# Hybrid decoder layer: the expert loop with all weights split, wider column blocks, a third of the residuals on GpSimd, a padded bias, and a gather that skips empty places

## The chip, the cores and the metric

One core of one Trainium2 chip runs the whole program. The metric is the device time of one execution in microseconds (us). Engines are called by the names of the profile: PE (TensorE's matmuls), PEld (its weight loads), DVE (VectorE), ACT (ScalarE), POOL (GpSimd), SP (SyncE, which issues DMAs here). SBUF is the on-chip memory, PSUM the accumulator memory of eight banks (`ps[:, bank, :]`), HBM the memory of the chip.

## The reference

One decoder layer on 512 tokens of width 1024, float32. After an attention branch and a convolution branch comes the mixture of experts, and then a gated input embedding. The change touches the experts, and in them:

```python
logits = xt @ w_router + b_router                 # 512 x 32
top_val, top_idx = lax.top_k(logits, 4)
gates = softmax(top_val)
# the 2048 (token, expert) pairs are sorted by expert and padded to blocks of 128 rows
def expert_block(e, rows):
    gu = xt[rows] @ w_gu[e] + b_gu[e]             # 128 x 2048
    gate = minimum(gu[:, ::2], 7.0)
    lin = clip(gu[:, 1::2], -7.0, 7.0)
    glu = gate * sigmoid(gate * 1.702)
    return ((lin + 1.0) * glu) @ w_down[e] + b_down[e]   # 128 x 1024
# each row is weighted by its gate and added to its token
```

An expert has 1024 x 2048 weights for gate and up (8.39 MB) and 1024 x 1024 for down (4.19 MB).

## The kernel before, in words

Everything ahead of the experts is called the dense stage here (to about 515 us), and what follows them (the input embedding) the last stage. The expert loop runs over blocks of 128 rows. In this run there are 35 blocks for 32 experts; each engine runs its own loop over them, and semaphores order them.

**Number format.** A float32 product is made from two halves of each operand. For a weight piece of 128 x 1024, ACT copies it from the ring to `w_hi`, which rounds it to fp32r (line 872, `hi`), and DVE subtracts, `w_lo = raw - w_hi` (line 1228, `lo`, "the residual"). PE then makes three matmuls, x_hi by w_hi, x_lo by w_hi and x_hi by w_lo ("split"). A matmul whose operands are plain float32 is called unsplit; it takes two records in the profile.

**Weights.** SP loads six chunks of 2 MB for an expert into the six slots of `ring` (lines 490 to 498). Chunks 0 to 3 are gate-up, each all eight k-tiles by 512 columns, so each run in HBM has 2 KB; chunks 4 and 5 are down, each four k-tiles by 1024 columns. A slot is loaded again, for the next expert, when its last residual is made (`lo_ready`) in the expert's last block, the sixth when its matmuls are done (`down_done`).

**A block.** 20 pieces are split: 16 of gate-up and the first four k-tiles of down. They pass through five buffers, and piece p is copied by ACT once piece p-5 has been used (`piece_used`). Gate-up goes in four chunks of 512 columns: 24 split matmuls, then one matmul that adds the bias (lines 1614 to 1616), `sel_c` by `bgu_parts`, both on 64 rows. After each chunk DVE makes gate, lin, their product and `h_tok` (lines 1262 to 1276, 128 x 256), ACT the sigmoid (903), and PE turns `h_tok` (`turn_h`, 1592). The first half of h is split (878 and 1233), the second stays float32 in `hT`. The second half of down is made unsplit by `down_whole` (1571) at the start of the next block; ahead of the first block it runs once for nothing (its rows get gate 0 and go to spare rows), and the last one stands behind the loop (1644). ACT then scales the result by the gate (`results_out`, 849), and POOL adds the rows to `sum_rows` by an indirect DMA (`scatter_before`, 596).

**x.** POOL gathers the 128 rows of the next block from `u_rows` by an indirect DMA once this block's x is turned (614 to 620). A place without a token reads row 0 there, since its entry in `from_tab` is 0; its result goes to a spare row. PE turns x into banks 4 and 5 (`turn_x`, 1551), ACT copies `x_hi` (886), DVE makes `x_lo` (1243).

The order of the work is written out by hand in each engine's loop. POOL makes no residual in the loop; it makes them in the dense stage (557), where it also adds convolution taps (550) while DVE multiplies and adds others (1011), and DVE combines the branches in lines 1088 to 1090.

Of the kernel before, what the change touches and what calls it, by code (L numbers as in the profile page):

```python
# [5 lines left out]
F32 = mybir.dt.float32  # L6
# [7 lines left out]
P = 128  # L14
# [4 lines left out]
BT = P  # L19


def trunk_layer(nc, x, p, g_mix, w_in, lambda_q1, lambda_k1, lambda_q2, lambda_k2, g_subln,
# [27 lines left out]
    NB, PW, PC = 5, 1024, 4096 // 1024  # L50
    KP = KD // PC
# [42 lines left out]
    with ExitStack() as ctx:  # L94
# [12 lines left out]
        with ExitStack() as first_use:  # L107
            def shared(name, w):
# [94 lines left out]
        sel_tab = sb("sel_tab", [2 * E, MAXB])  # L203
        sel_c = sb("sel_c", [2 * E, P], F32R)
# [41 lines left out]
        from_tab = sb("from_tab", [BT, MAXB], I32)  # L246
# [122 lines left out]
        dve_block = sem("dve_block")  # L369
# [4 lines left out]
        passed = {"pe": sem("pe_passed"), "pool": sem("pool_passed")}  # L374
# [60 lines left out]
        GUC = 4  # L435
        NPB = (SLOTS - 1) * PC
# [4 lines left out]
        def expert_chunk(e, c):  # L441
            if c < GUC:
                return w_gu_v[:, bass.ds(e, 1), :, c * 512:(c + 1) * 512].rearrange("q e k n -> q (e k) n")
            c -= GUC
            return w_dn_v[:, bass.ds(e, 1), c * 4:(c + 1) * 4, :].rearrange("q e k n -> q (e k) n")

        def chunk_slot(c):
            return flat(ring[:, c, :], 8 if c < GUC else 4)

        @block.sync  # L450
        def _(sp):
# [38 lines left out]
            with sp.Fori(1, E) as e:  # L490
                first = sp.value_load(starti[0:1, bass.ds(e, 1)], min_val=1, max_val=MAXB - 1)
                for c in range(SLOTS):

                    if c < SLOTS - 1:
                        sp.wait_ge(lo_ready, first * NPB + (c + 1) * PC)
                    else:
                        sp.wait_ge(down_done, first + 1)
                    sp.dma_start(chunk_slot(c), expert_chunk(e, c)).then_inc(ring_in[c], 16)
            total = sp.value_load(starti[0:1, E:E + 1], min_val=1, max_val=MAXB - 1)
            for c in range(2):  # L500
                sp.wait_ge(lo_ready, total * NPB + (c + 1) * PC)
                sp.dma_start(flat(ring[:, c, :], KD), cols(w_pg_v, c)).then_inc(ring_in[c], 16)
            sp.wait_ge(lo_ready, total * NPB + 3 * PC)
# [12 lines left out]
        def _(pool):  # L516
# [37 lines left out]
            for n_piece in range(len(pieces)):  # L554
# [10 lines left out]
                if n_piece == 19:  # L565
                    for j in LATE_TAPS:
# [15 lines left out]
                                         in_offset=bass.IndirectOffsetOnAxis(ap=from_c[:, 0:1], axis=0))\  # L582
# [5 lines left out]
            nc.gpsimd.tensor_copy(sel_c[:, :], sel_tab[:, 0:1].to_broadcast([2 * E, P])).then_inc(sel_ready, 1)  # L588
# [7 lines left out]
            def scatter_before(b):  # L596
# [14 lines left out]
            with pool.Fori(0, total) as b:  # L611

                pool.wait_ge(gathered, (b + 1) * 16)
                pool.wait_ge(x_turned, b + 1)
                nc.gpsimd.tensor_copy(from_c[:, :], from_tab[:, bass.ds(b + 1, 1)]).then_inc(from_ready, 1)
                pool.wait_ge(from_ready, b + 1)
                nc.gpsimd.sem_inc(passed["pool"], 1)
                nc.gpsimd.indirect_dma_start(out=xg, out_offset=None, in_=u_rows[:, :],
                                             in_offset=bass.IndirectOffsetOnAxis(ap=from_c[:, 0:1], axis=0))\
                    .then_inc(gathered, 16)  # L620
                scatter_before(b)

                pool.wait_ge(gu_done, b * GUC + GUC)
                nc.gpsimd.tensor_copy(sel_c[:, :], sel_tab[:, bass.ds(b + 1, 1)].to_broadcast([2 * E, P]))\  # L624
                    .then_inc(sel_ready, 1)
# [3 lines left out]
            pool.wait_ge(gathered, (total + 1) * 16)  # L629

        @block.scalar
        def _(act):
# [214 lines left out]
            nc.scalar.activation(bgu_parts, bgu, ACT.Copy).then_inc(bgu_hi, 1)  # L847

            def results_out(b):
# [4 lines left out]
                act.wait_ge(down_done, b + 1)  # L854
# [5 lines left out]
            act.wait_ge(ring_in[SLOTS - 1], (uses[SLOTS - 1] + 1) * 16)  # L860
            nc.scalar.sem_inc(down_in, 1)
            with act.Fori(0, E) as e:
                first = act.value_load(starti[0:1, bass.ds(e, 1)], min_val=0, max_val=MAXB - 1)
                end = act.value_load(starti[0:1, bass.ds(e + 1, 1)], min_val=1, max_val=MAXB - 1)
                with act.Fori(first, end) as b:
                    def hi(p):

                        c = p // PC
                        if p % PC == 0:
                            act.wait_ge(ring_in[c], (e + (uses[c] + 1)) * 16)  # L870
                        act.wait_ge(piece_used, b * NPB + (p + 1))
                        nc.scalar.activation(w_hi[p % NB], ring[:, c, p % PC * PW:(p % PC + 1) * PW], ACT.Copy)\  # L872
                            .then_inc(hi_ready, 1)

                    def h_out(c):
                        act.wait_ge(h_turned, b * GUC + (c + 3))
                        out, ready = (h_hi, h_hi_ready) if c < 2 else (hT, hT_ready)
# [10 lines left out]
                    for p in range(NB):  # L888
                        hi(p)
# [817 lines left out]
```

## Time and profile before

| what | value |
|---|---|
| median of 3 runs | 1955.38 us (1953.04 to 1956.81) |
| profiled execution, its span | 1956.4 us |
| expert loop, first gate-up to last down matmul | 522.17 to 1864.00 us |
| PE, DVE, ACT, POOL busy over the span | 1818.6, 1379.5, 1149.0, 290.2 us |
| HBM read, written | 464.02 MB, 26.21 MB |

The profile is one execution. The page gives no time of that execution other than its span; the span is 1.0 us over the median. Times in the timeline count from the span's start. The end of a matmul is modelled, so what one costs is read from the distance of starts. The slices of the page are 48.9 us each; the loop fills slices 11 to 38.

### The profile page before, as it was taken

The numbers are of one execution on the slowest core, as the hardware profiler recorded it, in microseconds if no ns is written. First come the engines' busy times: TensorE is split into PE (matmuls) and PEld (weight loads), VectorE is DVE, ScalarE is ACT, GpSimd is POOL, SyncE is SP. The second block draws the span as 40 slices with busy tenths as digits, with TensorE's granted clock in tenths as the row PEclk, the third lists the DMA queues.
The fourth block names the chain that finished last, engine by engine and source line by source line (L and its number), as shares of the span: only waits on it lengthen the run. The fifth ranks groups of instructions, "written<-read, shape, count | busy, mean of one in ns | idle before, by whom it ended". The sixth has DMA issues, their size and how long they took to land.

```text
span 1956.4 us, 24381 instructions
## 1 busy us (share of the span) xinstructions
PE 1818.6 (93%) x7296; PEld 1299.2 (66%) x7296; DVE 1379.5 (71%) x1805; ACT 1149.0 (59%) x1532; POOL 290.2 (15%) x321
## 2 busy tenths in 40 slices
PE   6982789997799999999999999999999999999977
PEld 5861468843577777677767767776777777677746
DVE  2599752213687887788788878877887888788743
ACT  3442532211477776777677677767776776777652
POOL 2682124400100100010110001010001100010000
PEclk9995889998899999999999999999999999999989
DMA  7220002264589999995899679489999999999811
GB/s 276 98 86 0 1 0 86 86 229 161 174 315 364 343 354 364 351 330 169 319 351 349 228 247 331 151 318 348 352 362 366 344 354 361 358 341 363 303 54 43
DMA packets 198944, 490.59 MB, mean 251 GB/s; under 512 B 6660, under 2 KB 7300, under 8 KB 198854
## 3 DMA queue, kind: packets, MB, share of 16 engines
q1 hardware_dynamic: 186630, 445.02, 62.3%
q0 software_dynamic: 11712, 43.00, 8.3%
q10 hardware_dynamic: 576, 2.23, 0.4%
q8 instruction: 16, 0.26, 0.1%
q14 instruction: 10, 0.08, 0.0%
HBM read 464.02 MB, written 26.21 MB: 251 GB/s over the span
## 4 chain that ended last, share of the span: by engine, by line
PE 87%; DVE 5%; issue 5%; ACT 2%; DMA 1%; DVEq 0%; POOL 0%; SPq 0%; POOLq 0%; ACTq 0%
PE ps L1321 82%; PE ps L1592 2%; PE ps L1553 2%; DVE R L1011 1%; DVE mx L1028 0%; PE ps L1330 0%; DMA X<-in_x 0%; ACT ringr L917 0%; DVE nrl L1037 0%; DMA R<-u_rows,from_c 0%; DVE X L975 0%; DVEq L1007 0%; DVE ps L1024 0%; DVE X L1066 0%; DVE R L1038 0%
## 5 line engine op out<-in xcount | busy, mean ns | idle before, releaser
L1228 DVE TENSOR_TENSOR UTr<-ring,R2r 128x1024 fp32r<-128x1024 f32 x560 | 675.7, 1219 | 197.1 <-ACT R2r L872 187.9
L1321 PE MATMUL ps<-R2r,R4r 128*128 128x512 f32 x2030 | 670.0, 403 | 0.0
L872 ACT ACTIVATE R2r<-ring 128x1024 fp32r<-128x1024 f32 x560 | 582.1, 1058 | 111.2 <-PE ps L1321 109.4
L1321 PE MATMUL ps<-UTr,R4r 128*128 128x512 f32 x1120 | 437.0, 390 | 0.0
L1321 PEld LDWEIGHTS ps<-R2r,R4r 128*128 128x128 f32 x2030 | 376.2, 188 | 86.3 <-issue 16.7
L1321 PE MATMUL ps<-ring,R 128*128 128x512 f32 x704 | 310.2, 595 | 2.3 <-DVE R L1090 2.3
L1321 PEld LDWEIGHTS ps<-UTr,R4r 128*128 128x128 f32 x1120 | 210.2, 188 | 45.3
L1321 PEld LDWEIGHTS ps<-ring,R 128*128 128x128 f32 x704 | 133.8, 190 | 156.9 <-issue 151.4
L1321 PE MATMUL ps<-R1r,R4r 128*128 128x512 f32 x770 | 213.1, 395 | 0.0
L1228 DVE TENSOR_TENSOR R1r<-ring,R1r 128x1024 fp32r<-128x1024 f32 x140 | 170.7, 1219 | 0.0
L1321 PEld LDWEIGHTS ps<-R1r,R4r 128*128 128x128 f32 x770 | 141.8, 188 | 36.9 <-issue 8.6
L872 ACT ACTIVATE R1r<-ring 128x1024 fp32r<-128x1024 f32 x140 | 148.2, 1059 | 20.0 <-PE ps L1321 18.8
L557 POOL TENSOR_TENSOR ringr<-ring,ringr 128x1024 fp32r<-128x1024 f32 (+1 forms) x52 | 112.8, 2178 | 180.4 <-ACT ringr L678 180.4
L1321 PE MATMUL ps<-UTr,ringr 128*128 128x512 f32 x512 | 125.1, 398 | 6.1 <-POOL ringr L557 6.1
L624 POOL CAST sel_c<-sel_tab 64x128 fp32r x35 | 10.1, 288 | 728.2 <-PE ps L1321 728.2
L1321 PEld LDWEIGHTS ps<-UTr,ringr 128*128 128x128 f32 x512 | 97.6, 192 | 28.9 <-issue 8.4
L606 POOL DMA_INDIRECT sum_rows<-R,to_c x36 | 58.0, 1610 | 333.2 <-ACT R L856 333.2
L1262 DVE TENSOR_SCALAR X<-ps 128x256 f32<-128x256 f32 x140 | 58.6, 418 | 66.1 <-PE ps L1321 66.1
L1011 DVE SCALAR_TENSOR_TENSOR R<-R,cvec 128x512 f32<-128x512 f32 x90 | 101.9, 1205 | 0.0
L903 ACT ACTIVATE X<-X 128x256 f32<-128x256 f32 x140 | 58.5, 418 | 73.3 <-DVE X L1262 73.3
L1321 PE MATMUL ps<-ringr 128*128 128x512 f32 x352 | 91.5, 389 | 0.0
L678 ACT ACTIVATE ringr<-ring 128x1024 fp32r<-128x1024 f32 (+1 forms) x52 | 47.1, 923 | 70.9 <-PE ps L1321 70.9
(236 smaller groups left out, 1767.5 us busy)
## 6 DMA issues: line engine op xcount, KB each, us to landing
ring<-in_w_gate_up SPq DMA_DIRECT2D x128, 2048.0 KB, 14.7
ring<-in_w_down SPq DMA_DIRECT2D x64, 2048.0 KB, 10.0
ring<-in_w_in SPq DMA_DIRECT2D x9, 2048.0 KB, 9.5
ring<-in_w_o SPq DMA_DIRECT2D x2, 2048.0 KB, 8.5
ring<-in_w_ple_gate SPq DMA_DIRECT2D x2, 2048.0 KB, 15.9
X<-in_x SPq DMA_DIRECT2D x4, 512.0 KB, 6.7
ring<-in_w_attn_out SPq DMA_DIRECT2D x1, 2048.0 KB, 7.6
ring<-in_w_conv_out SPq DMA_DIRECT2D x1, 2048.0 KB, 7.7
```

The costliest lines, as they stand in the source:

```text
L557: last = nc.gpsimd.tensor_tensor(flat(d_lo[n_piece % 2][:, to], k), w, flat(d_hi[n_piece % 2][:, to], k).bitcast(F32), ALU.subtract)
L606: nc.gpsimd.indirect_dma_start(out=sum_rows[:, :], out_offset=bass.IndirectOffsetOnAxis(ap=to_c[:, 0:1], axis=0), in_=y_sb, in_offset=None ...
L624: nc.gpsimd.tensor_copy(sel_c[:, :], sel_tab[:, bass.ds(b + 1, 1)].to_broadcast([2 * E, P]))\
L678: last = nc.scalar.activation(flat(d_hi[n % 2][:, to], k), w, ACT.Copy)
L872: nc.scalar.activation(w_hi[p % NB], ring[:, c, p % PC * PW:(p % PC + 1) * PW], ACT.Copy)\
L903: nc.scalar.activation(sig_b[:, c % 2], gate_b[:, c % 2], ACT.Sigmoid, scale=ALPHA)\
L1011: nc.vector.scalar_tensor_tensor(conv[:, t, :], z[:, t, bass.ds(j, S)], cvec[:, t, bass.ds(j, 1)], conv[:, t, :], ALU.mult, ALU.add).then_ ...
L1228: nc.vector.tensor_tensor(w_lo[p % NB], ring[:, c, p % PC * PW:(p % PC + 1) * PW], w_hi[p % NB].bitcast(F32), ALU.subtract).then_inc(lo_re ...
L1262: nc.vector.tensor_scalar(gate_b[:, o], g2[:, 0, :], LIMIT, None, ALU.min)\
L1321: return nc.tensor.matmul(o, a, b, start=start, stop=stop, **kw)
L1553: last = nc.tensor.transpose(ps[:, 4 + k // 4, (k % 4) * BT:(k % 4 + 1) * BT], xg[:, k * P:(k + 1) * P], ident[:, :])
L1592: last = nc.tensor.transpose(ps[:, 2 + c % 2, k * BT:(k + 1) * BT], h_tok[:, c % 2, k * P:(k + 1) * P], ident[:, :])
```

## The change

The expert loop is written anew on all engines; the dense stage and the last stage stay.

- All 24 pieces of a block are split, six chunks of four pieces. `down_whole`, `hT`, `down_in` and `down_done` are gone. `NB` is 6 buffers instead of 5.
- A gate-up chunk is now four k-tiles by 1024 columns, so each run in HBM has 4 KB. Gate-up goes in two halves of 1024 columns (two PSUM banks each), and the activation work is done on 128 x 512 twice in a block.
- The residuals of pieces 2, 5, 8, ... 23 are made by POOL, the other sixteen by DVE (`by_pool`). Whoever waits for a piece waits on the engine that makes it (`lo_wait`), and SP for both.
- The bias matmul runs on 128 rows: `sel_tab`, `sel_c` and `bgu_parts` are padded with zeros; POOL clears 64 x 2048 of `bgu_parts` once ahead of the loop.
- x is turned into banks 0 and 1. `x_hi` and `x_lo` of the next block are made at the end of the block before, and the gather runs one block further ahead. `from_tab` holds for a place without a token an index of 512 or more, and the indirect DMA leaves such rows out (`bounds_check=S - 1`); what stands in `xg` then is older rows.
- Result of a block: `results_out` waits for `piece_used` in place of `down_done`. On POOL the scatter stands between residuals 8 and 11, the gather behind residual 23.

```diff
-    NB, PW, PC = 5, 1024, 4096 // 1024
-    KP = KD // PC
+    NB, PW, PC = 6, 1024, 4
...
-        bgu_parts = R2r[0:2 * E, 4096:6144]
-        w_hi = [R2r[:, i * PW:(i + 1) * PW] for i in range(4)] + [R1r[:, 0:PW]]
-        w_lo = [UTr[:, i * PW:(i + 1) * PW] for i in range(4)] + [R1r[:, PW:2 * PW]]
-        gate_b, lin_b, sig_b, lg_b, h_tok = (X[:, 512 * i:512 * (i + 1)].rearrange("p (b n) -> p b n", b=2)
-                                             for i in range(5))
+        bgu_parts = R2r[:, 4096:6144]
+        w_hi = [R2r[:, i * PW:(i + 1) * PW] for i in range(4)] + [R1r[:, 0:PW], R1r[:, 2 * PW:3 * PW]]
+        w_lo = [UTr[:, i * PW:(i + 1) * PW] for i in range(4)] + [R1r[:, PW:2 * PW], R1r[:, 3 * PW:4 * PW]]
+        gate_b, lin_b, sig_b, h_tok = (X[:, 512 * i:512 * (i + 1)] for i in range(4))
...
-        GUC = 4
-        NPB = (SLOTS - 1) * PC
+        GUH = 2
+        NPB = SLOTS * PC
+        GUP = 2 * GUH * PC
         assert NPB % NB == 0
         w_gu_v = w_gate_up.rearrange("l e (k q) n -> q (l e) k n", q=P)
         w_dn_v = w_down.rearrange("l e (k q) n -> q (l e) k n", q=P)
         def expert_chunk(e, c):
-            if c < GUC:
-                return w_gu_v[:, bass.ds(e, 1), :, c * 512:(c + 1) * 512].rearrange("q e k n -> q (e k) n")
-            c -= GUC
+            if c < 2 * GUH:
+                return w_gu_v[:, bass.ds(e, 1), c % 2 * 4:(c % 2 + 1) * 4, c // 2 * 1024:(c // 2 + 1) * 1024]\
+                    .rearrange("q e k n -> q (e k) n")
+            c -= 2 * GUH
             return w_dn_v[:, bass.ds(e, 1), c * 4:(c + 1) * 4, :].rearrange("q e k n -> q (e k) n")
         def chunk_slot(c):
-            return flat(ring[:, c, :], 8 if c < GUC else 4)
+            return flat(ring[:, c, :], PC)
+        def raw_piece(p):
+            return ring[:, p // PC, p % PC * PW:(p % PC + 1) * PW]
+        def by_pool(p):
+            return p % 3 == 2
+        def split_before(p):
+            return sum(not by_pool(q) for q in range(p)), sum(by_pool(q) for q in range(p))
+        ND, NP = split_before(NPB)
+        def lo_wait(eng, b, p):
+            d, g = split_before(p + 1)
+            if by_pool(p):
+                eng.wait_ge(pool_lo_ready, b * NP + (NP + g))
+            else:
+                eng.wait_ge(lo_ready, b * ND + (ND + d))
...
-                    if c < SLOTS - 1:
-                        sp.wait_ge(lo_ready, first * NPB + (c + 1) * PC)
-                    else:
-                        sp.wait_ge(down_done, first + 1)
+                    d, g = split_before((c + 1) * PC)
+                    sp.wait_ge(lo_ready, first * ND + d)
+                    nc.sync.sem_inc(passed["sp"], 1)
+                    sp.wait_ge(pool_lo_ready, first * NP + g)
...
+            nc.gpsimd.memset(bgu_parts[2 * E:P, :].bitcast(F32), 0.0).then_inc(zeros_ready, 1)
+            pool.wait_ge(zeros_ready, 1)
+            nc.gpsimd.tensor_copy(sel_c[:, :], sel_tab[:, 0:1].to_broadcast([P, P])).then_inc(sel_ready, 1)
...
+                def lo(p):
+                    pool.wait_ge(hi_ready, b * NPB + (p + 1))
+                    nc.gpsimd.tensor_tensor(w_lo[p % NB], raw_piece(p), w_hi[p % NB].bitcast(F32), ALU.subtract)\
+                        .then_inc(pool_lo_ready, 1)
+                lo(2)
+                columns(b)
+                lo(5)
+                lo(8)
+                scatter_before(b)
+                lo(11)
+                lo(14)
+                lo(17)
+                pool.wait_ge(gu_done, b * GUH + GUH)
+                nc.gpsimd.tensor_copy(sel_c[:, :], sel_tab[:, bass.ds(b + 1, 1)].to_broadcast([P, P]))\
+                    .then_inc(sel_ready, 1)
+                lo(20)
+                lo(23)
+                pool.wait_ge(gathered, (b + 2) * 16)
+                pool.wait_ge(x_turned, b + 2)
+                nc.gpsimd.tensor_copy(from_c[:, :], from_tab[:, bass.ds(b + 2, 1)]).then_inc(from_ready, 1)
+                pool.wait_ge(from_ready, b + 2)
                 nc.gpsimd.sem_inc(passed["pool"], 1)
                 nc.gpsimd.indirect_dma_start(out=xg, out_offset=None, in_=u_rows[:, :],
...
+                                             in_offset=bass.IndirectOffsetOnAxis(ap=from_c[:, 0:1], axis=0),
+                                         bounds_check=S - 1, oob_is_err=False)\
                     .then_inc(gathered, 16)
...
-                act.wait_ge(down_done, b + 1)
+                act.wait_ge(piece_used, b * NPB + NB)
...
+            def x_hi_out(b):
+                act.wait_ge(x_turned, b + 1)
+                nc.scalar.activation(x_hi, ps[:, 0:2, :].rearrange("p a n -> p (a n)"), ACT.Copy)\
+                    .then_inc(x_hi_ready, 1)
+            x_hi_out(0)
             with act.Fori(0, E) as e:
                 first = act.value_load(starti[0:1, bass.ds(e, 1)], min_val=0, max_val=MAXB - 1)
                 end = act.value_load(starti[0:1, bass.ds(e + 1, 1)], min_val=1, max_val=MAXB - 1)
                 with act.Fori(first, end) as b:
...
+                    def hi(*pieces_of):
+                        for p in pieces_of:
+                            c = p // PC
+                            if p % PC == 0:
+                                act.wait_ge(ring_in[c], (e + (uses[c] + 1)) * 16)
+                            act.wait_ge(piece_used, b * NPB + (p + 1))
+                            nc.scalar.activation(w_hi[p % NB], raw_piece(p), ACT.Copy).then_inc(hi_ready, 1)
+                    def sig(ch):
+                        act.wait_ge(gate_ready, b * GUH + ch + 1)
+                        nc.scalar.activation(sig_b, gate_b, ACT.Sigmoid, scale=ALPHA).then_inc(sig_ready, 1)
+                    def h_out(ch):
+                        act.wait_ge(h_turned, b * GUH + (ch + 1 + GUH))
+                        nc.scalar.activation(h_hi[:, 4 * ch:4 * ch + 4, :],
+                                             ps[:, 4 + ch, :].rearrange("p (k n) -> p k n", k=4),
+                                             ACT.Copy).then_inc(h_hi_ready, 1)
                     nc.scalar.activation(gs[:, 1:2], epsc[:, 0:1], ACT.Sigmoid)
...
+                    hi(0, 1, 2, 3, 4, 5)
                     results_out(b)
...
+                    hi(6, 7, 8, 9, 10, 11, 12, 13)
+                    sig(0)
+                    hi(14, 15, 16, 17)
+                    h_out(0)
+                    hi(18, 19, 20, 21)
+                    sig(1)
+                    hi(22, 23)
+                    h_out(1)
+                    x_hi_out(b + 1)
...
-            link(nc.vector.tensor_copy(from_tab[:, :], tabf[:, 0, :]))
+            link(nc.vector.memset(from_tab[:, MAXB:], S))
+            link(nc.vector.tensor_copy(from_tab[:, 0:MAXB], tabf[:, 1, :]))
...
+            def x_lo_out(b):
+                dve.wait_ge(x_hi_ready, b + 1)
+                nc.vector.tensor_tensor(x_lo, ps[:, 0:2, :].rearrange("p a n -> p (a n)"), x_hi.bitcast(F32),
+                                        ALU.subtract).then_inc(x_split, 1)
+            dve.wait_ge(bgu_split, 1)
+            x_lo_out(0)
+            dve.wait_ge(sum_stored, 32)
             total = dve.value_load(starti[0:1, E:E + 1], min_val=1, max_val=MAXB - 1)
             with dve.Fori(0, total) as b:
...
+                def lo(*pieces_of):
+                    for p in pieces_of:
+                        dve.wait_ge(hi_ready, b * NPB + (p + 1))
+                        nc.vector.tensor_tensor(w_lo[p % NB], raw_piece(p), w_hi[p % NB].bitcast(F32),
+                                                ALU.subtract).then_inc(lo_ready, 1)
+                def h_lo_out(ch):
+                    dve.wait_ge(h_hi_ready, b * GUH + (ch + 1))
+                    ks = slice(4 * ch, 4 * ch + 4)
+                    nc.vector.tensor_tensor(h_lo[:, ks, :], ps[:, 4 + ch, :].rearrange("p (k n) -> p k n", k=4),
+                                            h_hi[:, ks, :].bitcast(F32), ALU.subtract).then_inc(h_split, 1)
+                def swiglu(ch):
+                    dve.wait_ge(gu_done, b * GUH + (ch + 1))
+                    g2 = ps[:, 2 * ch:2 * ch + 2, :].rearrange("p a n -> p (a n)").rearrange("p (n g) -> p g n", g=2)
+                    nc.vector.tensor_scalar(gate_b, g2[:, 0, :], LIMIT, None, ALU.min).then_inc(gate_ready, 1)
+                    nc.vector.tensor_scalar(lin_b, g2[:, 1, :], LIMIT, -LIMIT, ALU.min, ALU.max)\
                         .then_inc(gu_read, 1)
...
+                    dve.wait_ge(gate_ready, b * GUH + (ch + 1))
+                    dve.wait_ge(gu_read, b * GUH + (ch + 1 + GUH))
+                    nc.vector.scalar_tensor_tensor(lin_b, lin_b, 1.0, gate_b, ALU.add, ALU.mult)\
+                        .then_inc(lg_ready, 1)
+                    dve.wait_ge(lg_ready, b * GUH + (ch + 1))
+                    dve.wait_ge(sig_ready, b * GUH + (ch + 1))
+                    dve.wait_ge(h_turned, b * GUH + (ch + 2))
+                    nc.vector.tensor_tensor(h_tok, lin_b, sig_b, ALU.mult).then_inc(h_ready, 1)
+                lo(0, 1, 3, 4, 6, 7, 9, 10, 12, 13)
+                swiglu(0)
+                lo(15, 16)
+                h_lo_out(0)
+                lo(18, 19)
+                swiglu(1)
+                lo(21, 22)
                 h_lo_out(1)
...
+                x_lo_out(b + 1)
...
+                def gate_up(ch, ks):
+                    for k in ks:
+                        p = ch * KD + k
+                        lo_wait(pe, b, p)
+                        if k == 0:
                             pe.wait_ge(x_split, b + 1)
...
+                            pe.wait_ge(gu_read, b * GUH + (ch + 1))
+                        for j in range(2):
+                            o, js = ps[:, 2 * ch + j, :], slice(j * 512, (j + 1) * 512)
                             mm(o, x_hi3[:, k, :], w_hi[p % NB][:, js], k == 0, False)
                             mm(o, x_lo3[:, k, :], w_hi[p % NB][:, js], False, False)
                             last = mm(o, x_hi3[:, k, :], w_lo[p % NB][:, js], False, False)
                         last.then_inc(piece_used, 1)
...
+                    if ks[-1] == KD - 1:
+                        if ch == 0:
+                            pe.wait_ge(sel_ready, b + 1)
+                        for j in range(2):
+                            last = mm(ps[:, 2 * ch + j, :], sel_c[:, :],
+                                      bgu_parts[:, (2 * ch + j) * 512:(2 * ch + j + 1) * 512], False, True)
+                        last.then_inc(gu_done, 1)
+                def down(ks):
+                    for i in ks:
+                        p = GUP + i
+                        lo_wait(pe, b, p)
+                        if i % 4 == 0:
+                            pe.wait_ge(h_split, b * GUH + (i // 4 + 1 + GUH))
+                        if i == 0:
+                            pe.wait_ge(y_ready, b * 2 + 2)
+                        for k in range(2):
+                            js = slice(k * BANK, (k + 1) * BANK)
+                            o = ps[:, 6 + k, :]
+                            mm(o, h_hi[:, i, :], w_hi[p % NB][:, js], i == 0, False)
+                            mm(o, h_lo[:, i, :], w_hi[p % NB][:, js], False, False)
+                            last = mm(o, h_hi[:, i, :], w_lo[p % NB][:, js], False, i == FT - 1)
+                        last.then_inc(piece_used, 1)
+                gate_up(0, range(KD))
+                gate_up(1, range(4))
+                turn_h(0)
+                gate_up(1, range(4, KD))
+                down(range(3))
+                turn_h(1)
+                pe.wait_ge(gathered, (b + 2) * 16)
+                nc.tensor.sem_inc(passed["pe"], 1)
+                turn_x()
+                down(range(3, FT))
```

## Rows read from the trace of the kernel before

**Rows 1.** The page, shares of the span and the granted clock in 40 slices.
```profile
PE 1818.6 (93%) x7296; PEld 1299.2 (66%) x7296; DVE 1379.5 (71%) x1805; ACT 1149.0 (59%) x1532; POOL 290.2 (15%) x321
PEclk9995889998899999999999999999999999999989
```

**Rows 2.** Busy time by stretch: each engine's us (instructions), granted clock, DMA share, GB/s.
```profile
984.41:1022.73 38.32, 38.32 (x158) 27.54 (x157) 30.85 (x39) 27.18 (x34) 3.39 (x6) 1.00 1.00 356
522.17:1864.00 1341.83, 1341.83 (x5462) 964.48 (x5461) 1072.83 (x1360) 944.45 (x1147) 117.69 (x210) 1.00 0.91 322
```

**Rows 3.** Timeline of the expert loop, PE: start, duration, line, operation, count.
```profile
907.90 0.62 PE L1321 MATMUL ps<-R2r,R4r 128*128 128x512 f32 x2
...
909.26 0.62 PE L1321 MATMUL ps<-R2r,R4r 128*128 128x512 f32 x2
...
1857.15 7.03 PE L1321 MATMUL ps<-ring,R 128*128 128x512 f32 x16
1864.01 1.04 PE L1651 MATMUL ps<-ident,ring 128*128 128x128 f32 x8
```

**Rows 4.** Timeline around a bias matmul, and around the transposes of x.
```profile
923.41 0.39 PE L1321 MATMUL ps<-UTr,R4r 128*128 128x512 f32 x1
...
923.73 0.50 PE L1321 MATMUL ps<-R2r,sel_c 64*128 64x512 f32 x1
...
924.16 0.44 PE L1592 MATMUL ps<-ident,X 128*128 128x128 f32 x2
...
1853.51 1.04 PE L1553 MATMUL ps<-ident,R 128*128 128x128 f32 x8
...
1854.30 0.47 PE L1321 MATMUL ps<-R2r,R4r 128*128 128x512 f32 x1
```

**Rows 5.** DVE by line and shape (busy, mean ns | idle before); three residuals in the timeline.
```profile
L1228 DVE TENSOR_TENSOR UTr<-ring,R2r 128x1024 fp32r<-128x1024 f32 x560 | 675.7, 1219 | 197.1 <-ACT R2r L872 187.9
L1262 DVE TENSOR_SCALAR X<-ps 128x256 f32<-128x256 f32 x140 | 58.6, 418 | 66.1 <-PE ps L1321 66.1
L1197 DVE TENSOR_TENSOR X<-X,ps 128x512 f32<-128x512 f32 x8 | 5.0, 680 | 0.1
...
901.65 3.48 DVE L1228 TENSOR_TENSOR UTr<-ring,R2r 128x1024 fp32r<-128x1024 f32 x3
```

**Rows 6.** Dense stage, DVE beside POOL: line 1011, the timeline, the stretch 79.5 to 104.3.
```profile
L1011 DVE SCALAR_TENSOR_TENSOR R<-R,cvec x90: 733/736/2889, 75.9 to 177.1; 128x512 f32<-128x512 f32 x90
...
347.70 0.69 DVE L1089 TENSOR_TENSOR R<-R,ps 128x512 f32<-128x512 f32 x1
348.43 2.57 DVE L1090 TENSOR_TENSOR R<-R 128x512 f32<-128x512 f32 x1
...
348.05 2.40 POOL L557 TENSOR_TENSOR ringr<-ring,ringr 128x1024 fp32r<-128x1024 f32 x1 [2.08 <-ACT ringr L678]
...
79.50:104.30 24.80, 24.80 (x13) 1.00 0.24 86
...
79.50:104.30 24.80, 24.22 (x13) 1.00 0.24 86
```

**Rows 7.** ACT by line and shape: the weight copy and the table load.
```profile
L872 ACT ACTIVATE R2r<-ring 128x1024 fp32r<-128x1024 f32 x560 | 582.1, 1058 | 111.2 <-PE ps L1321 109.4
L883 ACT ACT_TABLE_LOAD x35 | 44.9, 1283 | 46.8 <-issue 46.6
```

**Rows 8.** By stretch, all engines: last are DMA share and GB/s.
```profile
977.50:980.00 2.50, 2.50 (x8) 1.06 (x7) 2.50 (x3) 2.50 (x3) 0.00 (x0) 1.00 1.03 410
...
960.00:974.00 14.00, 14.00 (x67) 10.92 (x66) 11.13 (x17) 7.85 (x12) 0.47 (x2) 1.00 1.05 387
```

**Rows 9.** PE by stretch before the loop: busy (instructions), granted clock, DMA share, GB/s.
```profile
80.00:140.00 60.00, 56.22 (x240) 1.00 0.22 80
204.00:270.00 66.00, 49.64 (x201) 0.81 0.00 1
```

**Rows 10.** Timeline where the loop begins.
```profile
511.54 1.97 PE L1553 MATMUL ps<-ident,R 128*128 128x128 f32 x8 [8.51 <-DMA R<-u_rows,from_c]
```

More of the change, by code:

```diff
@@ L628, in _ @@
             nc.gpsimd.sem_inc(y_free, 1)
-            pool.wait_ge(gathered, (total + 1) * 16)
+            pool.wait_ge(gathered, (total + 2) * 16)
         @block.scalar
@@ L846, in _ @@
             act.wait_ge(bgu_in, 32)
-            nc.scalar.activation(bgu_parts, bgu, ACT.Copy).then_inc(bgu_hi, 1)
+            nc.scalar.activation(bgu_parts[0:2 * E, :], bgu, ACT.Copy).then_inc(bgu_hi, 1)
             def results_out(b):
@@ L865, in _ @@
                 with act.Fori(first, end) as b:
[L866 to L877, printed above, removed]
-                        nc.scalar.activation(out[:, 2 * (c % 2):2 * (c % 2) + 2, :],
-                                             ps[:, 2 + c % 2, 0:2 * BT].rearrange("p (k n) -> p k n", k=2),
-                                             ACT.Copy).then_inc(ready, 1)
@@ L883, in _ @@
-                    nc.scalar.activation(gs[:, 1:2], epsc[:, 0:1], ACT.Sigmoid)
-                    act.wait_ge(x_turned, b + 1)
-                    nc.scalar.activation(x_hi, ps[:, 4:6, :].rearrange("p a n -> p (a n)"), ACT.Copy)\
-                        .then_inc(x_hi_ready, 1)
-                    for p in range(NB):
-                        hi(p)
-                    results_out(b)
-                    for c in range(GUC):
-                        p = PC * c + NB
-                        hi(p)
-                        hi(p + 1)
-                        if c >= 2:
-                            h_out(c - 2)
-                        if p + 2 < NPB:
-                            hi(p + 2)
-                        if p + 3 < NPB:
-                            hi(p + 3)
-                        act.wait_ge(gate_ready, b * GUC + c + 1)
-                        nc.scalar.activation(sig_b[:, c % 2], gate_b[:, c % 2], ACT.Sigmoid, scale=ALPHA)\
-                            .then_inc(sig_ready, 1)
@@ L1557, in _ @@
             nc.tensor.sem_inc(piece_used, NB)
[L1558 to L1559 removed]
+            nc.tensor.sem_inc(h_turned, GUH)
             pe.wait_ge(gathered, 16)
@@ L1590, in turn_h @@
                     nc.tensor.sem_inc(passed["pe"], 1)
-                    for k in range(2):
-                        last = nc.tensor.transpose(ps[:, 2 + c % 2, k * BT:(k + 1) * BT],
-                                                   h_tok[:, c % 2, k * P:(k + 1) * P], ident[:, :])
+                    for k in range(4):
+                        last = nc.tensor.transpose(ps[:, 4 + ch, k * BT:(k + 1) * BT],
+                                                   h_tok[:, k * P:(k + 1) * P], ident[:, :])
@@ L1637, in _ @@
-                for i in range(FT // 2):
-                    down_split(i)
-                    if i == 1:
-                        turn_h(GUC - 1)
-                        pe.wait_ge(gathered, (b + 2) * 16)
-                        nc.tensor.sem_inc(passed["pe"], 1)
-                        turn_x()
-            down_whole(total)
+                    if ks[-1] == KD - 1:
[5 more added lines that the diff above has]
+                        last.then_inc(gu_done, 1)
```

184 lines of the change are left out of this document (49 added, 135 removed).

## Prediction, made before the changed kernel had run

> **What bounds the kernel now.** I read the page's shares first: PE 93%, DVE 71%, ACT 59%, POOL 15% [rows 1]. A share over the whole span mixes stages, so next come the busy times by stretch. From the first gate-up matmul to the last down matmul, 522.17 to 1864.00, PE is busy for all 1341.83 us at full clock [rows 2]. This is the expert loop, 35 blocks (ACT's table load stands once in each, x35 [rows 7]), so 38.34 us a block; a single block, 984.41 to 1022.73, reads 38.32 [rows 2]. In it DVE is busy 30.85, ACT 27.18, POOL 3.39, and the DMA share is 1.00 at 356 GB/s. So PE sets the time, DVE has 7.5 us of slack, ACT 11, and DMA looks full too. The last is checked below.
>
> What a block costs on PE, from the order of its instructions: six split matmuls take 1.36 us from 907.90 to 909.26, so 0.227 each; sixteen records, which are the eight unsplit down matmuls, take 6.86, from 1857.15 to 1864.01 [rows 3]. A bias matmul on 64 rows takes 0.52: the matmul ahead of it starts at 923.41 and would yield after 0.227, and the next work starts at 924.16. Eight transposes take 0.79 [rows 4]. Sum: 120 x 0.227 = 27.2, + 6.9, + 4 x 0.52 = 2.1, + 16 x 0.10 = 1.6, + some 0.5 around the transposes = 38.3. It closes on the measured 38.32, so these terms can be trusted.
>
> **The change on PE (gain).** The eight unsplit down matmuls go (-6.86) and 24 split ones come (24 x 0.227 = +5.45). The four bias matmuls now run on 128 rows; what they cost lies between a split matmul (0.227) and today's 0.52. I take 0.227, as the 64-row shape is what sets them apart from their neighbours: -1.2, at worst 0. Transposes stay 16. PE needs 144 x 0.227 + 4 x 0.227 + 1.6 + 0.5 = 35.7 us a block, 2.6 less. Were PE still the bound, that is 35 x 2.6 = 91 us.
>
> **DMA.** 13.64 MB move in a block (356 GB/s x 38.32). With 2 KB runs the queue reached 387 GB/s between 960 and 974, and 410 where down weights with 4 KB runs flow [rows 8]. All weights come in 4 KB runs now, and gathered rows fall from 35 x 128 to 2048, 0.28 MB less a block. 13.36 MB at 387 to 410 GB/s is 32.6 to 34.5 us: below PE, no bound. A slot is refilled one period ahead, as before. The gather is issued after turn_x, a block ahead, so whatever its bounds check costs on POOL (0 to some 2 us) is hidden by the next block.
>
> The Trainium skill's page "SBUF — State Buffer", section "SBUF: two separate sides", gives HBM about 358 GB/s a core. By it 13.36 MB would take 37.3 us. Rows 8, at 387 and 410, speak against it.
>
> **ACT.** 24 copies of 1.06 (were 20), table load 1.28 and its 0.2 [rows 7], two result halves, x_hi and four half-size operations, some 5 together: 32 of 35.7 us. It fits beside PE; the sixth piece buffer gives it 8.2 us of lead.
>
> **DVE and POOL (loss).** DVE keeps 16 of 24 residuals; POOL gets 8 (pieces 2, 5, ... 23). Back to back, three residuals take 3.48 us, so a pitch of 1.14 [rows 5]. The activation work becomes 128x512 operations, twice four; one of that size takes 0.68 [rows 5], and as the residuals overlap by 0.08 in a row, I take 0.65 (0.60 to 0.68). DVE's own work: 16 x 1.14 = 18.2, + 8 x 0.65 = 5.2, + 2 h_lo of 0.65 = 1.3, + x_lo 1.2 = 25.9 us.
>
> What a residual on POOL costs the trace shows in the dense stage, where POOL makes the same kind from the same kind of operands, 128x1024 fp32r from two SBUF tensors. Alone it takes 2.40 us: 348.05 to 350.45 [rows 6]. The DVE operation 1090, 128x512 from two SBUF tensors, issued at 348.43, ends at 351.00: 2.57 us, where its neighbour 1089, of the same size but with one operand in PSUM, takes 0.69 although POOL's began inside it. Line 1011, two SBUF operands, has 733 ns at least and 2889 at most. And from 79.5 to 104.3 DVE starts 13 of them beside 13 POOL operations, so 1.9 us each, not 0.7 [rows 6]. So a POOL operation that reads SBUF shuts out a DVE operation with two SBUF operands until it is done: 2.889 - 0.733 = 2.15 us for each 1024-wide one. One turn each is the order in which they alternate.
>
> Now each of the 16 residuals on DVE has two SBUF operands (ring and w_hi), as have the product and h_tok of each half. Each of POOL's 8 residuals thus holds DVE for 2.15: 17.2 us. Nothing hides it, unless POOL's operation falls on DVE work with a PSUM operand (gate and lin, h_lo, x_lo: 4 x 0.65 + 1.3 + 1.2 = 5.1 us). Following the queues: in gate and lin POOL has nothing, as its piece 14 waits on ACT behind sig(0); at h_lo and x_lo ACT's queue (h_out ahead of the next copies, x_hi last) keeps POOL's next piece behind too. In between a DVE residual is always waiting: for each three pieces 2 x 1.14 + 2.15 = 4.43 us pass, against PE's 3 x 1.36 = 4.08. I take no overlap: period 25.9 + 17.2 = 43.1, and 43.3 with what DVE waits for sig. Bounds: full overlap 38.2; the whole POOL operation as hold, 8 x 2.40 for 17.2, 45.3. POOL itself has 8 x 2.4 + about 6 = 25 us and is no bound by itself. PE then works 35.7 of 43.3, 82%.
>
> The Trainium skill says in "SBUF — State Buffer", section "Who interferes with whom", that two SBUF inputs on VectorE contend with a GpSimd instruction that reads SBUF, and that the loser waits for the whole instruction. By that the block would be 45.3; rows 6 show the shorter 2.15, and the sum goes by it.
>
> **Ends of the loop.** Today the loop opens with an unsplit down of zeros and closes with the last real one; both go. Turn_x starts at 511.54 [rows 10]. Then 2.0 of transposes, 1 us of clearing matmuls, x_hi 1.0, first copy 1.06, x_lo beside it and the first residual 1.2: gate-up starts near 518.3, not 522.17. POOL's extra clearing of 64x2048 (about 2 us) lies beside the gather. The last PE work falls some 3 us before a full period ends, as x_lo and the next residual aren't waited for. Loop end: 518.3 + 35 x 43.3 - 3 = 2031, not 1864.0: +167. The profiled span is 1956.4, which is 1.0 over the median of the runs; what follows the loop is unchanged. 1956.4 + 167 = 2123 in the profile, 2122 as a median; I say **2124**, slower by 8.6%.
>
> **The rivals.**
> - POOL doesn't hold DVE, and PE stays the bound at 35.7: 518.3 + 35 x 35.7 = 1767.8 against 1864.0, so 1860. Rows 6 speak against it at every place where the two meet; for it only that 1228 itself was never seen beside POOL. 5%.
> - The holds are absent and HBM is the bound, at 356 GB/s 37.5 us: 518.3 + 1312.5 = 1830.8, so 1923. 2%.
> - The holds are real but fall on DVE's PSUM work and on its gaps: with half to all of 5.1 overlapped the period is 38.2 to 40.8, so 1945 to 2036; middle about 2000. For it: the queues drift, and 8 holds need only a little shift. Against: DVE is never idle in this regime, so each POOL operation meets a waiting residual. 13%.
> - PE's clock falls as well. PE would pause about 0.9 us after each three pieces. Between 80 and 140, busy 94%, it kept 1.00; between 204 and 270, busy 75%, the granted clock was 0.81, a mix of 2.4 and 1.2 GHz [rows 9]. At the lower level a block takes 2 x 35.7 = 71 us. Low for a tenth of the time gives 1 / (0.9/43.3 + 0.1/71) = 45.0, 2183; at 0.81 (low for 0.38) 50.8, 2386. It decides once the gaps are long enough for the chip to lower it, and these are short and even. 12%.
> - That stale rows in xg (places without a token are left out) change time: no, sizes are fixed.
>
> **Chances.** Holds without overlap 68%, own range 2070 to 2165 (period 41.8 to 44.5). With the third rival down to 2000 and the clock case up to 2200, the range is 2000 to 2200. Faster by over 0.2% (what a measurement can tell from no change): the first two, and the bottom of the third: 9%. Within 0.2%: 1%. Slower: 90%.
>
> **What would show it.** In the changed kernel: a DVE residual that reads 1.2 us singly and about 3.3 beside POOL, mean about 1.2 + 8 x 2.15 / 16 = 2.3; DVE busy near 100% in the loop, PE idle some 18% with DVE or POOL as releaser; DMA share well below 1, at some 310 GB/s. The down matmuls unchanged at 0.227, the bias step near 0.23. I am wrong if residuals stay at 1.22 beside POOL's (then 1860), if the period is under 41 (overlap), or if PE's clock is under 1.00 in the loop.

## The result

The changed kernel takes 2164.06 us (median of 4 runs, 2163.4 to 2166.24), the kernel before 1954.63 us (4 runs). The ratio is 1.1067, 95% interval 1.1052 to 1.1083: slower by 10.7%. The prediction was 2124, range 2000 to 2200. The profiled execution has a span of 2161.6 us.

The profile's page of the changed kernel: the shares of the engines, the granted clock in 40 slices, and the costliest groups of DVE, POOL and ACT's wait.

```profile
PE 1823.0 (84%) x7558; PEld 1397.0 (65%) x7558; DVE 1720.9 (80%) x1388; ACT 1249.0 (58%) x1533; POOL 1178.0 (54%) x604
PEclk9986799987999999999999999999999999999989
...
L1287 DVE TENSOR_TENSOR UTr<-ring,R2r 128x1024 fp32r<-128x1024 f32 x420 | 804.4, 1945 | 126.5 <-ACT R2r L934 125.8
L654 POOL TENSOR_TENSOR UTr<-ring,R2r 128x1024 fp32r<-128x1024 f32 x140 | 365.5, 2610 | 305.9 <-ACT R2r L934 305.9
L654 POOL TENSOR_TENSOR R1r<-ring,R1r 128x1024 fp32r<-128x1024 f32 x140 | 398.2, 2844 | 143.6 <-ACT R1r L934 138.9
L1287 DVE TENSOR_TENSOR R1r<-ring,R1r 128x1024 fp32r<-128x1024 f32 x140 | 359.6, 2569 | 0.0
L938 ACT ACTIVATE X<-X 128x512 f32<-128x512 f32 x70 | 44.1, 631 | 298.4 <-DVE X L1299 298.4
```

A DVE residual took 1219 ns on average before [rows 5]; now it takes 1945 and, in the buffers of R1r, 2569. There are fewer of them (560, not 700), yet they keep DVE busy for 804.4 + 359.6 us, 33.3 a block. By stretch, the whole loop and one block of it (columns as in [rows 2]):

```profile
517.24:2071.82 1554.58, 1358.55 (x5740) 1067.94 (x5741) 1418.08 (x944) 1046.76 (x1151) 1003.91 (x492) 0.95 0.78 272
1009.80:1054.20 44.40, 37.09 (x159) 28.98 (x158) 40.92 (x27) 28.72 (x33) 27.33 (x15) 0.96 0.83 297
```

The loop went from 1341.8 us [rows 2] to 1554.6, 44.4 a block where it was 38.3. PE is no longer busy throughout: it stands 196 us of the loop (1554.6 - 1358.6), 13%, and DVE works 91% of it. The loop still begins near 517 (522 before) and what follows it takes 89.8 us (2161.6 - 2071.82); before, 92.4 (1956.4 - 1864.0).

How a residual on POOL and one on DVE meet, in the timeline of one block (DVE, then POOL):

```profile
1061.66 1.21 DVE L1287 TENSOR_TENSOR R1r<-ring,R1r 128x1024 fp32r<-128x1024 f32 x1
1062.99 4.90 DVE L1287 TENSOR_TENSOR UTr<-ring,R2r 128x1024 fp32r<-128x1024 f32 x2
1067.82 0.68 DVE L1299 TENSOR_SCALAR X<-ps 128x512 f32<-128x512 f32 x1
...
1062.66 3.00 POOL L654 TENSOR_TENSOR R1r<-ring,R1r 128x1024 fp32r<-128x1024 f32 x1
1070.18 2.72 POOL L654 TENSOR_TENSOR UTr<-ring,R2r 128x1024 fp32r<-128x1024 f32 x1 [4.52 <-ACT R2r L934]
```

The two DVE residuals from 1062.99 take 4.90 us, not 2 x 1.14, around POOL's of 1062.66. The next residual of POOL is not made until 1070.18, as its copy stands on ACT behind the sigmoid: gate and lin, which read PSUM and could run beside POOL, run alone.

### The profile page after: what moved, and what is told of

Read it like the earlier page. It is cut to its first block, busy times and chain, and to the rows that moved or that the text cites. A ratio compares the mean times of both kernels' runs of the same rounds, so it can differ in the third digit from the quotient of the medians.

```text
span 2161.6 us, 25120 instructions
## 1 busy us (share of the span) xinstructions
PE 1823.0 (84%) x7558; PEld 1397.0 (65%) x7558; DVE 1720.9 (80%) x1388; ACT 1249.0 (58%) x1533; POOL 1178.0 (54%) x604
## 4 chain that ended last, share of the span: by engine, by line
PE 34%; issue 31%; DVE 22%; POOL 6%; ACT 5%; DVEq 1%; DMA 1%; POOLq 0%; ACTq 0%; SPq 0%
PE ps L1360 33%; DVE UTr L1287 9%; ACT R2r L934 3%; POOL UTr L654 2%; DVE X L1304 2%; DVE R1r L1287 2%; DVE X L1299 1%; POOL R1r L654 1%; DVE Xr L1293 1%; DVE X L1300 1%; POOL from_c L674 1%; POOL gate_c L639 1%; DVE R L1058 1%; POOL R L677 1%; ACT R L912 1%
## 5 line engine op out<-in xcount | busy, mean ns | idle before, releaser
L1287 DVE TENSOR_TENSOR UTr<-ring,R2r 128x1024 fp32r<-128x1024 f32 x420 | 804.4, 1945 | 126.5 <-ACT R2r L934 125.8
L654 POOL TENSOR_TENSOR UTr<-ring,R2r 128x1024 fp32r<-128x1024 f32 x140 | 365.5, 2610 | 305.9 <-ACT R2r L934 305.9
L654 POOL TENSOR_TENSOR R1r<-ring,R1r 128x1024 fp32r<-128x1024 f32 x140 | 398.2, 2844 | 143.6 <-ACT R1r L934 138.9
L1360 PE MATMUL ps<-R1r,R4r 128*128 128x512 f32 x1400 | 391.8, 393 | 17.3 <-DVE Xr L1293 15.3
L1287 DVE TENSOR_TENSOR R1r<-ring,R1r 128x1024 fp32r<-128x1024 f32 x140 | 359.6, 2569 | 0.0
L1360 PEld LDWEIGHTS ps<-R1r,R4r 128*128 128x128 f32 x1400 | 261.1, 188 | 90.2 <-DVE Xr L1293 25.7
L934 ACT ACTIVATE R1r<-ring 128x1024 fp32r<-128x1024 f32 x280 | 288.1, 1053 | 39.7 <-PE ps L1360 39.2
L938 ACT ACTIVATE X<-X 128x512 f32<-128x512 f32 x70 | 44.1, 631 | 298.4 <-DVE X L1299 298.4
L1617 PE MATMUL ps<-ident,X 128*128 128x128 f32 x280 | 44.3, 281 | 131.0 <-DVE X L1309 131.0
L1360 PE MATMUL ps<-R2r,Xr 128*128 128x512 f32 x280 | 127.7, 456 | 0.0
L1360 PE MATMUL ps<-R1r,Xr 128*128 128x512 f32 x280 | 109.5, 391 | 0.0
```

The costliest lines, as they stand in the source:

```text
L654: nc.gpsimd.tensor_tensor(w_lo[p % NB], raw_piece(p), w_hi[p % NB].bitcast(F32), ALU.subtract)\
L934: nc.scalar.activation(w_hi[p % NB], raw_piece(p), ACT.Copy).then_inc(hi_ready, 1)
L938: nc.scalar.activation(sig_b, gate_b, ACT.Sigmoid, scale=ALPHA).then_inc(sig_ready, 1)
L1287: nc.vector.tensor_tensor(w_lo[p % NB], raw_piece(p), w_hi[p % NB].bitcast(F32), ALU.subtract).then_inc(lo_ready, 1)
L1360: return nc.tensor.matmul(o, a, b, start=start, stop=stop, **kw)
L1617: last = nc.tensor.transpose(ps[:, 4 + ch, k * BT:(k + 1) * BT], h_tok[:, k * P:(k + 1) * P], ident[:, :])
```

## The experiments

Each edit is made on the changed kernel unless another is named. The time of a block is read from the distance of ACT's table loads, one in each block; in the changed kernel their mean distance is 44.3 us. Each ratio is to the kernel before as it was timed beside that run (medians of 1957.1 to 1957.8 us).

**All residuals on DVE.** POOL's list of residuals and SP's waits on it fall away with it.

```diff
-            return p % 3 == 2
+            return False
...
-                lo(0, 1, 3, 4, 6, 7, 9, 10, 12, 13)
+                lo(*range(14))
...
```

> All 24 residuals of a block on DVE, none on POOL; all else as in the changed kernel. Both theories (POOL's residuals hold DVE out; POOL's residuals merely arrive late for PE) expect the loss to vanish. DVE then has 24 x 1.14 + 7.7 = 35.1 us of work, PE 35.7, so 36.5 to 37.5 us a block with what is lost at the block's ends: 517 + 35 x 37 + 90 = 1902 us, 1885 to 1920, faster than the kernel before (1955). Is the loss not in POOL's residuals at all (clock, ring, gather), it stays near 2100.

Measured: 1910.2 us, ratio to the kernel before 0.9763 (0.9747 to 0.9779); 37.0 us a block. The whole loss is gone, and a gain is left. So it lay in the eight residuals on POOL, and not in the ring, the gather or the new halves. What now keeps a block from PE's 35.5 the waits say; PE's waits of this kernel (us in total, times, longest):

```profile
PE ps L1357 <- DVE Xr L1290: 43.0, 35, 1.2
```

Once in each block, 1.2 us: PE waits for the low part of the second half of h.

**Half as many on POOL.** Edit: `p % 6 == 2`, the lists to match.

> Four residuals on POOL (pieces 2, 8, 14, 20), twenty on DVE. Theory hold: each costs DVE 2.15 and saves it 1.14, so 30.5 + 8.6 = 39.1, about 40 us a block with POOL's short copies: 2007 us, half of the way between all on DVE and eight on POOL. Theory late arrival: each block still waits for a POOL piece of 2.4 us against six buffers of 1.36, so nothing much changes from eight or it vanishes wholly; no halving.

Measured: 1978.3 us, ratio 1.011 (1.0093 to 1.0127); 39.1 us a block. The sum of holds had 39.1 too, but not by these terms: DVE's residuals show holds of (420 x 1.637 + 280 x 1.214) / 35 - 20 x 1.22 = 5.0 us and the product 0.9, so 5.9 of the 8.6 taken, and DVE stands idle for 2.5 of 39.07 us. The steps from 0 to 4 to 8 residuals on POOL are 37.0, 39.1, 44.3: the second four cost 5.3 us, more than twice the first. With none on POOL DVE had 1.7 us free (37.0, of which it worked 35.3), and the first four use some of that up.

**POOL only writes.** The same places, the same waits, three quarters of the time on POOL (1.80 us, where a residual takes 2.4 alone), but no reads. The kernel leaves out the low part of those eight pieces:

```diff
-                    nc.gpsimd.tensor_tensor(w_lo[p % NB], raw_piece(p), w_hi[p % NB].bitcast(F32), ALU.subtract)\
-                        .then_inc(pool_lo_ready, 1)
+                    nc.gpsimd.sem_inc(passed["pool"], 1)
+                    nc.gpsimd.memset(w_lo[p % NB].bitcast(mybir.dt.bfloat16), 0.0).then_inc(pool_lo_ready, 1)
```

> As the changed kernel, but POOL writes zeros into w_lo (memset, 2048 bf16 elements a partition, about 2 us) in place of its eight residuals: it leaves out the low part of those weights. POOL then occupies about the same time and reads no SBUF. Theory hold by reading: DVE's residuals go back to 1.22 us each also beside POOL, the block to 36 to 37 us, 1870 to 1900. Theory late arrival: POOL's pieces come almost as late as before, and the block stays above 42 us, 2080 or more. Were writes to hold DVE too: 8 x 1.9 = 15 us, about 41 us a block, 2050.

Measured: 1852.42 us, ratio 0.9464 (0.9448 to 0.948); 35.47 us a block with PE busy throughout. The lines of POOL's and of DVE's operations in it (count: min/median/max ns, first and last start):

```profile
L655 POOL MEMSET UTr<- x140: 1799/1804/1805, 518.1 to 1749.8; 128x2048 bf16 x140
```
```profile
L1287 DVE TENSOR_TENSOR UTr<-ring,R2r x420: 1217/1226/1227, 516.1 to 1752.1; 128x1024 fp32r<-128x1024 f32 x140
L1287 DVE TENSOR_TENSOR R1r<-ring,R1r x140: 1217/1219/1259, 520.0 to 1753.3; 128x1024 fp32r<-128x1024 f32 x140
```

And DVE's in the changed kernel:

```profile
L1287 DVE TENSOR_TENSOR UTr<-ring,R2r x420: 1205/1219/3773, 515.8 to 2061.1; 128x1024 fp32r<-128x1024 f32 x140
L1287 DVE TENSOR_TENSOR R1r<-ring,R1r x140: 1208/3393/3969, 521.4 to 2062.2; 128x1024 fp32r<-128x1024 f32 x140
```

Beside a POOL that writes for 1.80 us no DVE residual takes over 1.26; beside one that reads, up to 3.97. It is POOL's reading that holds DVE. As these writes also end earlier than residuals would, this run alone doesn't exclude that POOL's late pieces add to the loss; the last experiment does without them.

**The bias on 64 rows again**, on top of all on DVE. Edit: `sel_c[0:2 * E, :]` and `bgu_parts[0:2 * E, ...]` in the bias matmul.

> All residuals on DVE, and the four bias matmuls again on 64 rows. If the padding is worth what the prediction took (0.52 to 0.227 each) and PE sets the block, 4 x 0.29 = 1.2 us a block, 41 us in all slower than all on DVE; if DVE sets the block, no change.

Measured: 1924.0 us, ratio 0.9835 (0.9819 to 0.9852), 13.8 us above all on DVE; 37.5 us a block, +0.5. The forecast of 1.2 was too high. In the timeline the four steps from the matmul ahead of a pair of bias matmuls to the second one behind it take 1.31 us on 64 rows (1016.18 to 1017.49) and 0.92 on 128 (989.51 to 990.43 in the next experiment's kernel): 0.39 a pair, 0.78 a block. Of it 0.5 showed here; the other 0.3 came out of PE's wait for the low part of h, which fell from 43.0 to 33.1 us in all. Before, each of the four stood alone between other shapes, at 0.52.

**The order at the block's end**, all on DVE:

```diff
-                lo(20, 21, 22, 23)
-                h_lo_out(1)
+                lo(20, 21)
+                h_lo_out(1)
+                lo(22, 23)
```

> All residuals on DVE, and in DVE's list the low part of the second half of h stands ahead of residuals 22 and 23 instead of behind them. With all on DVE, PE stood 1.2 us in each block waiting for just that operation, at 36.98 us a block; the kernel whose POOL only writes ran at 35.47, PE busy throughout. Theory (the order at the block's end is what keeps PE off its 35.5): 35.5 to 36.0 a block, 1854 to 1875 us. Rival (DVE's own 35.1 us of work is the bound, the wait only its place): 36.5 to 37.0 still, 1890 to 1910.

Measured: 1851.72 us, ratio 0.9463 (0.9447 to 0.9479), 35.47 us a block. One block by stretch:

```profile
1000.00:1035.47 35.47, 35.47 (x166) 29.45 (x165) 34.87 (x36) 29.57 (x34) 4.08 (x6) 1.00 1.02 385
```

PE is busy for all of it and DVE for 34.87, so both are nearly full; the wait was an order, not DVE's amount of work. This version beats both kernels: 5.4% below the kernel before, 14% below the changed one.

**The gather of all places**, on top of that order. Edit: `from_tab` is copied from `tabf[:, 0, :]` again.

> As e_order, but places without a token gather row 0 again, so 0.28 MB more are read in a block. The prediction held this edit free. If DMA has room at this pace, no change (within 2 us of e_order); if DMA is near its bound, up to 0.28 MB / 0.38 = 0.7 us a block, 26 us.

Measured: 1854.29 us, ratio 0.9467 (0.9452 to 0.9483), 35.47 us a block: no difference to the order alone that these intervals can tell. The edit is free here and brings nothing.

**2 KB runs**, on top of that order. Edit: each gate-up chunk is loaded as `[:, :, 0:512]` and `[:, :, 512:1024]`.

> As e_order, but each gate-up chunk is loaded by two DMAs of 512 columns, so its runs in HBM have 2 KB again (SP issues 10 loads an expert, not 6). 13.36 MB at the 387 GB/s that 2 KB runs reached is 34.5 us: just under PE's 35.5, so at most 1 us a block (0 to 35 us) slower, with the DMA share at 1.0. If 2 KB runs don't matter at all, the share stays near 0.83.

Measured: 1853.45 us, ratio 0.9466 (0.9451 to 0.9482), 35.47 us a block; no difference either. Between 1200 and 1300 us DMA moves 370 GB/s at a share of 1.04 with 2 KB runs and 372 at 1.01 with 4 KB, and PE is busy for all 100 us in both. The share alone doesn't tell a bound. It also depends on the stretch: between 1000 and 1071 us it is 0.86 and 0.81.

**The changed kernel with that order.** Edit: `lo(21)`, `h_lo_out(1)`, `lo(22)`.

> The changed kernel with eight residuals on POOL and the same exchange at the block's end (low part of h ahead of residual 22). DVE is held or busy nearly always there, so an order alone should bring little: 43.5 to 44.3 us a block, 2135 to 2164. If the block's end and not the holds made the loss, it falls below 2050.

Measured: 2142.55 us, ratio 1.095 (1.0931 to 1.0968), 43.7 us a block, 21.5 us less than the changed kernel. So the order at the block's end was worth 0.6 us of its 44.3, and an order alone doesn't take the loss away.

**Reads that nobody needs.** The order as above, all on DVE, and POOL subtracts eight times a block:

```diff
+                    nc.gpsimd.tensor_tensor(Xr[:, 2048:3072], gB[0][:, :], gB[1][:, :], ALU.subtract)\
+                        .then_inc(pool_lo_ready, 1)
+                    pool.wait_ge(pool_lo_ready, b * 8 + (p // 3 + 1))
```

> As e_order (all 24 residuals on DVE, 35.47 us a block), and POOL does eight subtractions of 128x1024 from two SBUF tensors in each block that nobody needs or waits for; only DVE's work and POOL's reads are left to explain a loss. Theory hold: DVE's 35.1 us + 8 holds of 2.15 less what falls on DVE's work with a PSUM operand and on its gaps; with the changed kernel's measured 14.5 us of holds 49.6, with all 17.2 52.3 us a block: 2340 to 2440 us. Theory that a late POOL residual made the loss: nobody waits for these, so 35.5 a block, 1852 us. By the Trainium skill (SBUF - State Buffer, Who interferes with whom), the loser waits for the whole instruction, 8 x 2.4: up to 54.3 us a block, 2510.

Measured: 2446.0 us, ratio 1.2508 (1.2481 to 1.2535), 52.4 us a block. Nobody waits for these results, so here a late residual on POOL can't be the cause: POOL's reads alone are enough for a loss. DVE in a stretch of 100 us:

```profile
1000.00:1100.00 100.00, 78.19 (x313) 60.92 (x314) 99.55 (x69) 56.81 (x63) 57.20 (x28) 0.91 0.42 139
```

DVE is never free (99.55), so every hold is paid in full: (52.4 - 34.9 - 0.2) / 8 = 2.16 us for one, with the 34.9 that DVE works in a block without POOL's reads. Its residuals alone show (560 x 2.053 + 280 x 1.707) / 35 - 24 x 1.22 = 17.2 us, 2.15 for each of the eight. The prediction had 2.15 from line 1011 of the dense stage [rows 6]. The time was 6 us above the top of what was expected for the full holds.

## Why the prediction was right, and where it missed

The mechanism and its price were right. That 2124 came within 40 us of 2164 is in part luck: the holds came 2.7 us a block short of the forecast and DVE's idle time 3.7 over it, and the clock fell, to which the forecast had given only 12%.

- **The mechanism and its place.** POOL's residuals hold DVE out, and DVE instead of PE sets the block. Shown by three runs: without them the loss goes (1910), with writes in their place it goes (1852), with idle reads it comes back (2446). The signs came out weaker than forecast: a DVE residual takes 2.10 us on average (2.3 forecast), DVE is busy for 91% of the loop (near 100%), PE idle for 13% (18%).
- **The price of a hold, 2.15.** Measured 2.16 where DVE is full. By the Trainium skill ("SBUF — State Buffer", "SBUF: two separate sides") the loser waits for the whole instruction. An estimate by that, 8 x 2.4 us with the 2.4 of a residual alone on POOL, would be 54.3 in the last experiment; 52.4 were measured, and the measurement decides. That only POOL's reads count, as the Trainium skill says ("SBUF — State Buffer", "Who interferes with whom"), the run with writes bears out.
- **How much of the holds falls on DVE: mis-sized.** Taken: all, 17.2 us a block. In the changed kernel the residuals show (420 x 1.945 + 140 x 2.569) / 35 - 16 x 1.22 = 14.1 us, and the product (line 1304) 2 x 0.18 = 0.4. So 14.5; the missing 2.7 must have fallen where DVE stood idle or read PSUM. With them DVE works 40.5 us a block (1418.1 / 35), which leaves 26.0 for its own work, 25.9 in the forecast.
- **DVE's idle time: mis-sized the other way.** Taken: 0.2 us. Measured: 44.4 - 40.5 = 3.9 a block over the whole loop, of which 3.6 (126.5 us in 35 blocks) stand ahead of residuals, nearly all in waiting for ACT's copies. The 3.7 more of idle time and the 2.7 less of holds make 44.4 out of 43.3, and with 35 blocks 38 of the 40 us between 2124 and 2164. Where DVE waits, its timeline tells: in every block 0.45 us at residual 15, whose copy stands behind the first sigmoid, about 1.2 at residual 6, whose copy stands behind the two halves of the result, and about 0.5 or more at residual 3. The rest, about 1.1 us a block on average, falls on 13 of the blocks and goes with the clock (below). ACT in turn waits at its sigmoids for DVE's gate 298.4 us in all, 8.5 a block, where it waited 73.2 us with all residuals on DVE. That ACT, once blocked there, comes late to the copies at the next block's start is argued from the order of its queue; no run moved the sigmoid.
- **The ends of the loop.** Gate-up began at 517.2 (518.3 predicted). The 3 us that were to be saved at the last block weren't: 35 blocks at the 44.33 between table loads are 1551.6, and the loop takes 1554.6. What follows the loop was taken as unchanged and is 2.6 us shorter.
- **PE.** 35.7 a block predicted, 35.47 measured in the kernels that PE bounds. The bias step on 128 rows costs 0.23, as taken; but in its new place, two in a row, the padding is worth 0.78, not 1.2.
- **DMA and gather.** No bound, as predicted: 385 GB/s in a block at 35.47 us with PE busy for all of it.
- **The clock: the step that failed.** The prediction gave this rival 12%, as PE's gaps would be short and even, and named a clock under 1.00 as a sign of being wrong. The granted clock is 0.95 in the loop: it is at the lower of its two levels for a tenth of it. Here are two neighbouring blocks (PE busy, clock, DMA share, GB/s). PE has waited for the low part of h in both; in the first, after 0.81 us, it goes on at full clock, in the second, after 2.09 us, at the lower level:

```profile
1000.80:1004.80 4.00, 3.98 (x17) 1.00 0.77 232
1044.50:1048.50 4.00, 3.46 (x8) 0.57 0.69 180
```
```profile
1045.04 0.80 PE L1360 MATMUL ps<-R2r,R4r 128*128 128x512 f32 x1 [2.09 <-DVE Xr L1293]
...
1046.06 0.63 PE L1360 MATMUL ps<-UTr,R4r 128*128 128x512 f32 x1
1046.49 0.63 PE L1360 MATMUL ps<-R2r,R4r 128*128 128x512 f32 x1
```

At that level a split matmul takes 0.43, 1.9 times 0.227. PE then frees the weight buffers later, ACT copies later, and DVE stands. The first wait of DVE at residual 3, in the first block and in the second:

```profile
1004.97 2.54 DVE L1287 TENSOR_TENSOR UTr<-ring,R2r 128x1024 fp32r<-128x1024 f32 x1 [0.81 <-ACT R2r L934]
...
1050.72 1.92 DVE L1287 TENSOR_TENSOR UTr<-ring,R2r 128x1024 fp32r<-128x1024 f32 x1 [2.34 <-ACT R2r L934]
```

The first block takes 44.1 us, the second 45.7, though PE goes on after its wait at nearly the same place in both, 1.5 and 1.6 us after the table load. Of the 33 blocks from the second to the last but one, 13 have the lower clock there and take 45.6 us on average; the other 20 have it elsewhere and take 43.6. In four of those 20 PE goes on as late, at 1.5 to 1.6 us, and they take 43.1 to 44.2, on average 43.8. So an estimate from these blocks is 1.7 us for each of the 13, some 0.6 a block over the loop and 22 us in all, where the rival's case of a tenth at the lower level had 1.7 a block. With the low part of h moved ahead, in the changed kernel, no block takes over 44.7 us, and the clock between 560 and 1700 us is 0.98 in place of 0.95: the 0.6 us that this order gained came together with the clock, and no run parts the two.

## What to carry to other kernels

Before work is given to POOL beside DVE, look in the profile for a place where the two already meet, and compare a DVE operation of two SBUF operands with one whose operand is in PSUM: if the first stretches, charge each POOL operation that reads SBUF to DVE, in full where DVE has no time free (2.16 us each) and for the most part otherwise (14.5 of 17.2 us in the changed kernel). Here giving away 1.14 us of DVE's work cost 2.15, and the other parts of the change, with all residuals left on DVE and one operation moved ahead, gave 5.4%. A forecast of such a loop also needs the waits between the queues: here DVE stood 3.6 us a block for ACT's copies while ACT stood 8.5 for DVE's gate, and a slower PE reached DVE through the buffers that it freed late.

## What was not expected of the hardware

- Small copies on POOL are stretched beside DVE as well: `gate_c`, one element a partition, took 199 ns at least and 1178 in the median beside DVE's residuals (lines as above: min/median/max). With all residuals on DVE it falls beside the low part of x, which reads one operand from PSUM, and takes 198 in the median:

```profile
L639 POOL COPY gate_c<-gate_tab x36: 199/1178/1193, 520.4 to 2067.6; 128x1 f32 x36
```

- A DMA share of 1.0 at 370 GB/s, with PE never short of weights. All on DVE, at 37.0 us a block, had a share of 0.97 to 0.99 at 360 to 366 GB/s in two blocks, and the better order, at 35.47, 1.02 at 385 in one: a share near 1.0 left room for more.
- POOL's writes of 128 x 2048 bf16 took 1.80 us in the median and no DVE residual beside them over 1.26: what POOL's reads do to DVE, its writes don't. The 31 writes that took 2.3 to 2.4 us each began while the scatter's indirect DMA, POOL's operation before them, was still shown as running.
